# Token norms by four column groups and a spread over TensorE, with a new order of TensorE's work in the expert dispatch

### What does this kernel compute?

```python
def rms_norm(x, g):
    xf = x.astype(jnp.float32)
    y = xf * lax.rsqrt(jnp.mean(xf * xf, axis=-1, keepdims=True) + EPS)
    return (y * g.astype(jnp.float32)).astype(x.dtype)
...
    hp = rms_norm(xp, norm_g[l, 1]) * (1.0 + mp[4]) + mp[3]
    hs = rms_norm(xs, norm_g[l, 1]) * (1.0 + ms[4]) + ms[3]
...
def moe_tokens(h, rw, rb, w1, w3, w2, s1, s3, s2):
    s = jax.nn.sigmoid(h.astype(jnp.float32) @ rw.astype(jnp.float32))
    _, idx = lax.top_k(s + rb.astype(jnp.float32), TOP_K)
    g = jnp.take_along_axis(s, idx, axis=-1)
    g = g / jnp.sum(g, axis=-1, keepdims=True) * ROUTE_SCALE
    routed = moe_dispatch(h, idx, g, w1, w3, w2)
    shared = (jax.nn.silu(h @ s1) * (h @ s3)) @ s2
    return (routed + shared).astype(h.dtype)
```

### What does the change do?

The square sums become four matmuls with 32 columns of ones, each on 136 tokens (`TQ`) and each into 32 partitions of its own, so that root and reciprocal run on 128x136. `norm_pe` then spreads the reciprocal over all partitions with a single column of the identity, repeated 128 times, as weights, into bank 3 of PSUM, from which VectorE reads it. In `dispatch`, TensorE's program has another order, the small products lie in another bank, and the whole product with `w3` stands after the table. In `experts`, the wait for the last copies of y stands within the overflow loop.

```diff
@@ -96,6 +96,7 @@
 
 
 N_CONSTS = 14
+TQ = T // 4
 NSLAB = 12
 EARLY = 2
 CHUNKS = KT // 2
@@ -238,10 +239,11 @@
                 dve.wait_ge(vec, 1)
 
 
-def square_sum(g, pe, sq, k):
-
-    for t0, n, c0 in HALVES:
-        last = pe.matmul(g.ps[:, 0, c0:c0 + n], g.ones[:], sq[:, t0:t0 + n], start=(k == 0), stop=(k == KT - 1))
+def square_sum(g, pe, sq, k, last_k=KT - 1):
+
+    for q in range(4):
+        last = pe.matmul(g.ps[32 * q:32 * q + 32, 0, 0:TQ], g.ones[:, 0:32], sq[:, TQ * q:TQ * q + TQ],
+                         start=(k == 0), stop=(k == last_k))
     return last
 
 
@@ -283,8 +285,8 @@
         self.l, self.s, self.std, self.rstd = l, s, std, rstd
         self.sq_done, self.odd_done, self.pair_done, self.ss_done = (g.sem(x) for x in (
             "sq_done", "odd_done", "pair_done", "ss_done"))
-        self.std_done, self.rstd_done, self.h_half, self.h_done = (g.sem(x) for x in (
-            "std_done", "rstd_done", "h_half", "h_done"))
+        self.std_done, self.rstd_done, self.spread, self.h_half, self.h_done = (g.sem(x) for x in (
+            "std_done", "rstd_done", "spread", "h_half", "h_done"))
 
 
 def norm_squares_act(g, act, nm):
@@ -307,15 +309,24 @@
 
     for k in range(0, KT, 2):
         pe.wait_ge(nm.pair_done, k // 2 + 1)
-        for t0, n, c0 in HALVES:
-            last = pe.matmul(g.ps[:, 0, c0:c0 + n], g.ones[:], g.hT[:, k, t0:t0 + n],
-                             start=(k == 0), stop=(k == KT - 2))
+        last = square_sum(g, pe, g.hT[:, k], k, KT - 2)
     last.then_inc(nm.ss_done, 1)
 
 
+def norm_pe(g, pe, nm):
+
+    pe.wait_ge(nm.rstd_done, 1)
+    for q in range(4):
+        for t0, t1 in ((TQ * q, min(TQ * q + TQ, TP)), (TP, T)):
+            if t0 >= TQ * q and t1 <= TQ * q + TQ:
+                last = pe.matmul(g.ps[:, 3, t0:t1], g.ident[:, 32 * q:32 * q + 1].to_broadcast([P, P]),
+                                 nm.rstd[:, t0 - TQ * q:t1 - TQ * q], start=True, stop=True)
+    last.then_inc(nm.spread, 1)
+
+
 def norm_act(g, act, nm):
 
-    act.activation(halves(nm.std), both(g.ps[:, 0]), ACT.Sqrt, bias=g.epsv[:], scale=1.0 / D).then_inc(nm.std_done, 1)
+    act.activation(nm.std, g.ps[:, 0, 0:TQ], ACT.Sqrt, bias=g.epsv[:], scale=1.0 / D).then_inc(nm.std_done, 1)
     for k in range(KT):
         act.wait_ge(nm.h_half, 2 * (k + 1))
         for t0, n, gr in GROUPS:
@@ -327,11 +338,11 @@
 
     dve.wait_ge(nm.std_done, 1)
     dve.reciprocal(nm.rstd, nm.std).then_inc(nm.rstd_done, 1)
-    dve.wait_ge(nm.rstd_done, 1)
+    dve.wait_ge(nm.spread, 1)
     for k in range(KT):
         for t0, n, gr in GROUPS:
             dve.scalar_tensor_tensor(out=g.hT[:, k, t0:t0 + n], in0=g.xT[:, k, t0:t0 + n],
-                                     scalar=g.scaleA[:, nm.l, nm.s, k, gr:gr + 1], in1=nm.rstd[:, t0:t0 + n],
+                                     scalar=g.scaleA[:, nm.l, nm.s, k, gr:gr + 1], in1=g.ps[:, 3, t0:t0 + n],
                                      op0=ALU.mult, op1=ALU.mult).then_inc(nm.h_half, 1)
 
 
@@ -347,7 +358,7 @@
         cktok = g.sb("cktok", [P, 4, 2, 512], c)
         raw, sq = g.sb("raw", [P, 2, T], c), g.sb("sq", [P, 2, T], c)
         std, rstd = g.sb("std", [P, 2, T], c), g.sb("rstd", [P, 2, T], c)
-        nm = Norm(g, 0, 0, std[:, 0], rstd[:, 0])
+        nm = Norm(g, 0, 0, std[:, 0, 0:TQ], rstd[:, 0, 0:TQ])
         raw_out, q_part = g.sem("raw_out"), g.sem("q_part")
         qkg, qkgs = a.qkg, g.sb("qkgs", [P, 4], c)
         oh, t5, rel, small_in = a.oh, a.t5, a.rel, a.small_in
@@ -402,6 +413,7 @@
 
             @block.tensor
             def _(pe):
+                norm_pe(g, pe, nm)
                 for i in range(16):
                     n, j = divmod(i, 4)
                     if j == 0:
@@ -981,7 +993,7 @@
     with ExitStack() as c:
         rw, rb, w1, w3, w2 = g.rw, g.rb, g.w1s, g.w3s, g.w2s
         w_in, rb_in = g.rw_in, g.rb_in
-        nm = Norm(g, l, 1, g.sb("std", [P, T], c)[:], g.sb("rstd", [P, T], c)[:])
+        nm = Norm(g, l, 1, g.sb("std", [P, TQ], c)[:], g.sb("rstd", [P, TQ], c)[:])
         s, sel, z = g.sb("s", [P, 5, NE], c), g.sb("sel", [P, 5, NE], c), g.sb("z", [P, 5, NE], c)
         biased, lgT, fold = g.sb("biased", [P, 5, NE], c), g.sb("lgT", [P, T], c), g.sb("fold64", [P, NE], c)
         m8, tot = g.sb("m8", [P, 5, 8], c), g.sb("tot", [P, 5, 2], c)
@@ -1023,7 +1035,7 @@
 
             return g.ps[:, b // 2, (b % 2) * 512:(b % 2) * 512 + 512]
 
-        small = flat(6)
+        small = flat(1)
         N_IOTAS = 14
         with nc.Block() as block:
             @block.sync
@@ -1113,37 +1126,40 @@
                 for tt, (t0, n) in enumerate(TILES):
                     last = pe.matmul(flat(0)[0:n, tt * NE:(tt + 1) * NE], lgT[:, t0:t0 + n], fold[:], start=True, stop=True)
                 last.then_inc(lg_tok, 1)
-                for i in range(2, 10):
+                for i in range(2, 4):
                     turn_rows(i)
-                shared_up(0, w1, 2, up1, [3, 4, 5, 6, 7])
-                pe.wait_ge(sg, 2)
+                shared_up(0, w1, 2, up1, [3])
+                for i in range(4, 6):
+                    turn_rows(i)
+                shared_up(0, w1, 2, up1, [4])
                 pe.wait_ge(sel_done, 2)
                 for tt, (t0, n) in enumerate(TILES):
                     last = pe.transpose(g.ps[0:NE, 1, t0:t0 + n], sel[0:n, tt, :], g.ident[0:n, 0:n])
                 last.then_inc(mt_done, 1)
-                pe.wait_ge(g.w3_in, 16)
-                shared_up(0, w3, 0, up3, [0, 1])
+                shared_up(0, w1, 2, up1, [5, 6])
                 pe.wait_ge(key_done, 1)
                 pe.wait_ge(consts, N_IOTAS)
-                pe.wait_ge(ht_out, 10)
                 pe.matmul(small[0:NE, 0:NE], g.ones[0:NE, 0:NE], diag[:], start=True, stop=True).then_inc(kr_done, 1)
-                shared_up(0, w3, 0, up3, [2])
+                shared_up(0, w1, 2, up1, [7])
                 pe.wait_ge(place_done, 1)
                 pe.matmul(small[0:1, NE:2 * NE], eidx[:], place[:], start=True, stop=True).then_inc(be_done, 1)
-                shared_up(0, w3, 0, up3, [3])
+                for i in range(6, 8):
+                    turn_rows(i)
                 pe.wait_ge(blocks_done, 1)
                 pe.matmul(small[0:NE, 2 * NE:2 * NE + 1], before[:], blocks[:], start=True, stop=True)
                 pe.matmul(small[0:NE, 2 * NE + 1:2 * NE + 2], g.ones[0:NE, 0:NE], blocks[:], start=True, stop=True
                           ).then_inc(st_done, 1)
-                shared_up(0, w3, 0, up3, [4, 5])
+                for i in range(8, 10):
+                    turn_rows(i)
                 pe.wait_ge(code_done, 1)
+                pe.wait_ge(ht_out, 10)
                 for tt, (t0, n) in enumerate(TILES):
                     last = pe.transpose(flat(7)[0:n, tt * NE:(tt + 1) * NE], cum[:, t0:t0 + n], g.ident[0:NE, 0:NE])
                 last.then_inc(dt_done, 1)
-                shared_up(0, w3, 0, up3, [6, 7])
+                shared_up(1, w1, 1, up1, [0, 1, 2, 3, 4])
                 pe.wait_ge(own_done, 1)
                 pe.matmul(small[0:1, 0:NOV], eidx[:], owns[:], start=True, stop=True).then_inc(ov_done, 1)
-                shared_up(1, w1, 1, up1, range(KT))
+                pe.wait_ge(sil_done, 1)
                 for tt, (t0, n) in enumerate(TILES):
                     pe.wait_ge(pos_done, tt + 1)
                     pe.wait_ge(id_col, 8 * tt + 8)
@@ -1151,8 +1167,13 @@
                         last = pe.matmul(flat(5)[:, 0:NCOL], poshot[0:n, tt % 2, j, :], colhot[0:n, tt % 2, j, :],
                                          start=(tt == 0 and j == 0), stop=(tt == 4 and j == 7))
                     last.then_inc(tab_mm, 1)
-                pe.wait_ge(hid_done, 1)
-                shared_up(1, w3, 0, up3, range(KT))
+                    if tt < 3:
+                        shared_up(1, w1, 1, up1, [5 + tt])
+                pe.wait_ge(ov_tables, 2)
+                pe.wait_ge(g.w3_in, 16)
+                shared_up(0, w3, 0, up3, range(KT))
+                pe.wait_ge(tab_done, 1)
+                shared_up(1, w3, 2, up3, range(KT))
                 pe.wait_ge(w2_turned, 1)
 
             @block.scalar
@@ -1290,9 +1311,6 @@
                 for tt in range(2, 5):
                     hot_columns(tt)
                     hot_places(tt)
-                dve.wait_ge(sil_done, 1)
-                dve.wait_ge(up3, 1)
-                dve.tensor_tensor(halves(hid[:, 0]), both(g.ps[:, 0]), halves(sil[:]), ALU.mult).then_inc(hid_done, 1)
                 dve.wait_ge(tab_mm, 5)
                 dve.tensor_copy(tab[:], flat(5)[:, 0:NCOL]).then_inc(tab_done, 1)
                 dve.wait_ge(tab_done, 1)
@@ -1301,9 +1319,12 @@
                 dve.tensor_copy(g.to_row[:], vals[:]).then_inc(rows_done, 1)
                 dve.wait_ge(rows_done, 1)
                 dve.tensor_scalar(g.from_row[:], g.to_row[:], PAIR_ROWS - 1, None, ALU.bitwise_and).then_inc(rows_done, 1)
```

(11 more changed lines are left out.)

### Where does the old version spend its time?

One profiled execution on the slowest core, in us unless ns is written; L12 is line 12 of the kernel. 1 busy time (PEld: TensorE's weight loads), 2 busy tenths in 40 slices (PEclk: granted clock), 3 DMA queues, 4 the chain that ended last, 5 costly groups with the idle time before them and its releaser, 6 DMA issues. The chain is left out here.

```text
span 2504.7 us, 39972 instructions
## 1 busy us (share of the span) xinstructions
PE 2263.1 (90%) x16389; PEld 1226.1 (49%) x16389; DVE 732.6 (29%) x1674; ACT 479.6 (19%) x1036; POOL 224.5 (9%) x267
## 2 busy tenths in 40 slices
PE   6999599897899999999977989879799999999986
PEld 4874255595533333333364766559543333333336
DVE  3452367513311111111154212451521111111116
ACT  2120244303211111111102212110321111111111
POOL 0000100001111111111100000000111111111110
PEclk8999698898999999999988999879899999999998
DMA  7210575502799999999772320030589999999957
GB/s 269 106 45 24 187 270 205 205 13 92 319 409 382 415 407 399 391 394 398 299 291 69 68 51 18 0 101 1 216 315 402 416 406 420 373 389 401 394 202 298
DMA packets 163683, 629.68 MB, mean 251 GB/s; under 512 B 45312, under 2 KB 55328, under 8 KB 113836
## 3 DMA queue, kind: packets, MB, share of 16 engines
q1 hardware_dynamic: 133868, 548.81, 56.8%
q0 software_dynamic: 28384, 76.08, 7.9%
q10 hardware_dynamic: 1248, 2.23, 0.2%
HBM read 593.40 MB, written 62.87 MB: 262 GB/s over the span
## 5 line engine op out<-in xcount | busy, mean ns | idle before, releaser
L1482 PE MATMUL ps<-early_slots,hgT 128*32 128x512 f32 x3328 | 462.8, 602 | 26.1 <-issue 22.2
L1482 PE MATMUL ps<-late_slots,hgT 128*32 128x512 f32 x2688 | 421.9, 603 | 12.5 <-issue 10.0
L1482 PEld LDWEIGHTS ps<-early_slots,hgT 128*32 128x32 f32 x3328 | 127.8, 111 | 252.7 <-issue 246.4
L1498 PE MATMUL ps<-early_slots,hidT 128*32 128x512 f32 x1664 | 232.7, 595 | 1.8 <-DVE y L1617 1.8
L1610 DVE SCALAR_TENSOR_TENSOR hidq<-ps,gate,silu 128x256 f32<-128x256 f32 x94 | 45.5, 484 | 589.8 <-ACT silu L1574 581.2
L1498 PE MATMUL ps<-late_slots,hidT 128*32 128x512 f32 x1344 | 210.7, 595 | 1.0 <-DVE hidT L1642 1.0
L1482 PEld LDWEIGHTS ps<-late_slots,hgT 128*32 128x32 f32 x2688 | 111.7, 111 | 197.7 <-issue 189.0
L1574 ACT ACTIVATE silu<-ps 128x256 f32<-128x256 f32 x92 | 35.2, 383 | 827.3 <-PE ps L1482 827.3
L1339 POOL DMA_INDIRECT hg<-h_rows,from_row x92 | 93.2, 1013 | 936.6 <-DVE gate L1605 881.4
L1617 DVE COPY y<-ps 128x512 f32<-128x512 f32 x92 | 63.7, 692 | 338.8 <-PE ps L1498 338.8
L416 PE MATMUL ps<-hT,ring 128*128 128x272 f32 x512 | 122.9, 399 | 10.1 <-ACT hT L322 10.1
(11 more groups left out here) (367 smaller groups left out, 2584.0 us busy)
## 6 DMA issues: line engine op xcount, KB each, us to landing
early_slots<-in_exp_w_dram SPq DMA_DIRECT2D x234, 1024.0 KB, 14.7
late_slots<-in_exp_w_dram SPq DMA_DIRECT2D x150, 1024.0 KB, 15.2
modw<-in_w_mod_dram SPq DMA_DIRECT2D x40, 1024.0 KB, 5.2
early_slots<-y_pairs SPq DMA_DIRECT2D x20, 1024.0 KB, 18.2
ring<-in_ab_w_in_dram SPq DMA_DIRECT2D x6, 2048.0 KB, 9.0
late_slots<-y_pairs SPq DMA_DIRECT2D x12, 1024.0 KB, 18.7
slab<-in_w_mod_dram SPq DMA_DIRECT2D x4, 2048.0 KB, 19.9
ring<-in_c_w_in_dram SPq DMA_DIRECT2D x4, 2048.0 KB, 11.1
```

Of the source, the lines that this page charges most:

```text
L1482: last = pe.matmul(flat(UP)[UNIT * j:UNIT * j + UNIT, :].rearrange("p (a n) -> p a n", a=2), hgT[:, k, UNIT * j:UNIT * j + UNIT], w13[slot ...
L1498: last = pe.matmul(flat(Y[half])[UNIT * j:UNIT * j + UNIT, :], hidT[:, k, UNIT * j:UNIT * j + UNIT], w2[slots[j]][:, k, half * 512:half * ...
```

### What were the times without the change?

| what | value |
|---|---|
| median of 3 runs | 2511.34 us (2505.77 to 2515.99) |
| profiled execution | 2506.45 us, span 2504.7 us |
| mean granted TensorE clock | 0.943 of full speed |
| TensorE matmul busy | 2263.1 us (90%) |
| VectorE, ScalarE, GpSimd busy | 732.6, 479.6, 224.5 us |
| HBM | 262 GB/s over the span |

### What was expected?

The prediction took TensorE to bound the kernel where the change acts; 7 us (sums) + 1 us (norms) + 12 us (dispatch order) = 20 us of gain gave 2491 us, range 2479 to 2502.

### What happened to the run time?

Faster: a run takes 0.57% less time than it did.

The changed kernel takes 2494.09 us (median of 16 runs, 2481.44 to 2509.87) where the kernel before takes 2506.15 us (16 runs, 2498.93 to 2522.91): ratio 0.9943, 95% interval 0.9917 to 0.9968. By the ratio that is about 14 us faster, from 8 to 21. The profiled execution of the changed kernel took 2503.88 us, one of its slower ones.

A forecast was written before the change was run, and what follows sets the result against it.

The forecast's parts named there:

- the sums of squares: Output projections, both layers: sums in four column groups save 0.45 us for each of eight tiles per layer, 7 us.
- the norms: Norms at four places: cheaper reciprocal loses about 2.6 us, the round through TensorE costs about 2 us; 1 us gained overall.
- the order in dispatch: Dispatch, both layers: earlier selection and table, overflow owners' idle time covered; 6 us for each of two dispatches, 12 us.
- the step that the forecast stressed: Dispatch: TensorE turns the selection about 5 us earlier, not behind five shared-expert steps; 3.37 us idle before overflow owners covered.
- the forecast's worry: Dispatch: less filler covers the routing chain; in the no-gain case TensorE waits on VectorE as long as before, about 2511 us.
- The last shared product takes 9.29 us for what takes 7.66 us at the fast rate: Dispatch, shared expert: the last product ran slow at 9.29 us; both third-weight products now run in one piece.

### Why was the prediction right, and where its terms were off?

The forecast was 20 us of gain, 2491 us, summed from 7 us for the sums of squares, 1 us for the norms and 12 us for the order in dispatch; measured were 2494.09 us and about 14 us of gain, by the ratio 0.9943 (0.9917 to 0.9968). That the time came within 3 us is partly luck: the forecast counted from 2511.34 us, the median of three runs, and sixteen runs of the same kernel have 2506.15 us. The largest term and its mechanism were right; the two smaller terms were too high. The main cause is the new order of TensorE's work in dispatch: with it alone (and the moved wait for y), norms and sums as before, the kernel took 2495.06 us against 2513.20 us, ratio 0.9943. With the norms and sums alone it took 2504.89 us, ratio 0.9990 (0.9958 to 1.0022), so what they save in their own stages does not show in the whole.

**The order in dispatch, forecast at 12 us for both layers: right, within what the runs can tell.** The order alone measured about 14 us, from 8 to 20. The forecast's reason was that TensorE turned the selection of experts only behind five steps of the shared expert, and then stood 3.4 us before the owners of the overflow blocks. The selection is now turned 5.2 us earlier after the norm's root (ScalarE's square root), and that wait is gone. In layer 1, from the norm's root to the experts' first rows, 74.7 and 73.8 us (two profiles) became 68.3 us (both). TensorE's waits there fell from 7.1 to 3.2 us in the first pair of traces: the 3.4 us for the overflow owners, 1.8 us for ScalarE's copies of turned rows and 1.0 us for the one-hot columns went, and 1.1 us for the selection came. The forecast named the first; the copies it did not name. Turning only the selection earlier brought layer 1 to 70.3 us and took the owners' wait away, so the step that the forecast stressed is the main one there, by one profile. Against the forecast's worry, the filler that was moved away cost only about one us more of waiting for VectorE's codes (0.6 to 1.7 us), beside the 1.1 us for the selection. Layer 0 gained more, 80.4 and 77.2 us to 67.0 and 67.2 us. There the waits for the copies of turned rows were 4.1 us, and in the first pair of profiles the granted clock rose with it. Not all of that is the order: with the norms and sums alone, in the old order, this stretch took 73.4 us, and 74.2 us with only the table's matmuls put between other steps, so under the old order the stretch spans 73.4 to 80.4 us. Windows of before, in the attention stretch and in dispatch of layer 0 (from:to, length; busy us and records of the five engines; granted clock; DMA share; GB/s):

```profile
180.00:510.00 330.00, 287.42 (x2350) 166.44 (x2348) 162.72 (x410) 95.34 (x267) 6.34 (x11) 0.87 0.49 173
...
590.00:664.00 74.00, 62.47 (x310) 46.56 (x311) 32.68 (x93) 26.51 (x72) 8.67 (x8) 0.87 0.52 206
```

And of after:

```profile
180.00:528.00 348.00, 305.90 (x2352) 172.54 (x2350) 163.66 (x411) 95.78 (x267) 6.34 (x11) 0.83 0.46 164
...
605.00:666.00 61.00, 55.07 (x314) 42.54 (x315) 32.33 (x92) 26.19 (x72) 8.69 (x8) 0.96 0.62 248
```

In the last line of each, the same records but four take TensorE 62.47 us at a mean clock of 0.87 and 55.07 us at 0.96.

The table of rows for the gathers came 12.0 us earlier, counted from the norm's root (63.8 to 51.8 us), and just over half of it reached the experts in layer 1: both third-weight products, 14.93 us, now stand between the table and the end.

**"The last shared product takes 9.29 us for what takes 7.66 us at the fast rate": not the order's doing.** In a second profile of the unchanged kernel the same product took 7.60 us, and with the order alone the two products took 16.62 us where after has 14.93. In which product a 1.2 GHz stretch falls differs between executions: the granted clock over it was 0.81 in the first profile and 1.00 in the second. The Trainium skill says (TensorE: Matmul & The Clock Gate, What's actually happening) that the slow clock is the default and activity releases it; the trace of before agrees, where the first eight router matmul records behind 8.41 us of idleness took 2.08 us and the next eight 1.14 us.

**The sums, forecast at 7 us, were mis-sized: about 4.4 us.** From the output projection to the norm, layer 1 took 74.0 to 74.2 us in all five profiles with the old sums and 71.9 us in all three with the new; layer 0 scatters more, and its means before and after differ by 2.2 us too. The forecast put each column tile's sums at 0.24 us and the changes from 128x128 to 128x32 tiles and back at 0.2 to 0.3 us together, a cost that no row of the kernel before showed: 0.45 us saved of 0.92 us. Measured was 0.23 us. The sums' slot shrank by 0.56 us to 0.36 us, but the projection next to it grew by 0.33 us. Less 0.24 us for the sums themselves, an estimate by columns from the experts' 512-column matmuls (64 records in 7.07 us), these 0.69 us leave 0.45 us for the two changes, about double what was put for them. The Trainium skill (TensorEngine Tiling (Array Packing), Key Properties) says that a change of tiling mode drains TensorE; the trace agrees, with weight loads held for 0.24 us at one change and 0.21 us at the other.

**The norm, forecast at 1 us over all four: about 0.4 us, since the clock took it back in layer 1.** The forecast weighed a cheaper reciprocal against the spread over TensorE. Root to first scaling got 0.96 us shorter in layer 1 (4.34 to 3.38 us), as it expected. But the router behind it then ran at 1.2 GHz for 6.1 us at a stretch: its second eight records took 2.08 us instead of 1.14 us, and its last matmuls began 15.7 us after the root instead of 15.2, alike in all three profiles with the new norm and all five with the old. In layer 0 it went the other way: the second eight records took 1.1 or 1.2 us instead of 1.6 or 1.7 us, and the last matmuls began 15.3 or 15.4 us after the root instead of 16.1 to 16.3. So the norms before the experts gained 0.9 us in one layer and lost 0.5 us in the other; the forecast had no term for the clock behind the norm. The other two norms wait for loads as forecast: layer 0's first for the input weights, layer 1's first for the gate biases, for 5.1 us.

**Left out of the forecast: the wait for y.** With it inside the overflow loop, the first overflow block starts 4.08 us after the last down products began instead of 4.92 us in layer 1, 0.84 us less, and 0.71 us less in layer 0. Whether this reached the end of the span is not shown, and it is part of the order's run. Timeline of before, then of after:

```profile
2411.33 3.64 PE L1498 MATMUL ps<-early_slots,hidT 128*32 128x512 f32 x32 [0.92 <-DVE y L1617]
...
2416.25 7.07 PE L1482 MATMUL ps<-late_slots,hgT 128*32 128x512 f32 x64 [1.28 <-DVE y L1617]
```

```profile
2410.42 3.64 PE L1519 MATMUL ps<-early_slots,hidT 128*32 128x512 f32 x32 [0.92 <-DVE y L1638]
...
2414.50 7.08 PE L1503 MATMUL ps<-late_slots,hgT 128*32 128x512 f32 x64 [0.44 <-ACT hgT L1606]
```

**Where the rest went.** By the mean of two profiles each, the changed stretches (both output projections, both stretches from norm to experts) are 22 us shorter; the spans are 15 us shorter. The difference stands mostly in layer 0's attention, where no line was changed: 332.6 us in the mean before and 340.4 us after. Its clock varies from run to run: 0.87 and 0.83 in the first pair of profiles, with TensorE busy for 287.42 and 305.90 us on practically the same number of records (the first line of each pair of windows above). Over eight profiles it took 327.0 to 338.1 us with the old norm (five) and 333.8 to 344.1 us with the new (three). These overlap; that the new norm lengthens attention by about 4 us is neither shown nor excluded. But over all runs the clock does differ. Its mean over the span was 0.936 in 16 runs of the changed kernel and 0.935 in 12 with the norms and sums alone, against 0.940 in 23 runs of the kernel before and 0.941 in 12 with the order alone; single runs of a kernel scatter by about 0.004 around that. So the lower clock goes with the new norm and sums. As an estimate by proportion, were TensorE never waiting, half a per cent of clock would be some 12 us, more than the 4.4 us of the sums; how much of it reached the span is not shown. One place of it is the router of layer 1 (above); how much falls into attention stays open. One profile of each kernel, 2504.7 and 2502.1 us, would have shown a gain of 2.6 us, since attention took 17 us more in the second.

### What carries over to other kernels?

Look first at what an engine waits for between small dependent steps, and put the matmul that feeds the long chain ahead of the filler, not behind it: here the selection's transposition, moved ahead of five steps of a product, brought 3.5 to 4.4 us in one layer by one profile, as much as the cheaper sums saved in both. Count a pair of tile-shape changes in a stream of full-width matmuls before cutting a small product into column groups; here the changes took 0.45 us a column tile where the smaller sums alone would have saved some 0.7 us. Look at the granted clock behind a step that was made shorter, not only at the step: here 0.96 us saved ahead of the router turned into 0.5 us lost behind it, in one of two layers. Compare stages, not spans, when a stage with a wavering clock can differ by 17 us between two profiles.

### What did the runs show that was not expected?

A stretch in which no line differs, layer 0 from the input projection to the output projection, took from 327.0 to 344.1 us in eight profiles, and its mean granted clock was 0.87 in one and 0.83 in another. The mean granted clock of the whole kernel fell from 0.940 to 0.935 with the new norms and sums alone, although these are less work. The reciprocal on VectorE took 3.55 us for 544 columns and 1.00 us for 136, 6.25 ns for each further column, so a quarter of the columns is nearly a quarter of the time; the spread back over the partitions by TensorE took 1.88 us at layer 1's second norm and 2.42 us at its first, which is most of what was saved.
